# Wide groups beside the searches: the second half of the value columns shared between TensorE and VectorE

## The chip, the cores and the metric

The kernel runs on one core of a Trainium2 chip. The metric is the device time of one launch in microseconds (us), lower is better; it is given as the median of several runs. TensorE, VectorE, ScalarE, GpSimd and SyncE appear in the rows as PE, DVE, ACT, POOL and SP; PEld is TensorE's weight load.

## What is computed

One decoder block over 1024 tokens of 1024 columns, all in float32: attention and a short convolution, then a layer that picks single-neuron experts, then a final norm. The change touches only the weighted sum at the end of the expert layer:

```python
def chunk(xc):                      # 128 tokens; 8 such chunks
    q = (xc @ wq).reshape(PEER_CHUNK, PEER_HEADS, PEER_DK)
    s1 = jnp.einsum('thd,hnd->thn', q[..., :D_HALF], keys[0])
    s2 = jnp.einsum('thd,hnd->thn', q[..., D_HALF:], keys[1])
    v1, i1 = lax.top_k(s1, PEER_TOPK)
    v2, i2 = lax.top_k(s2, PEER_TOPK)
    ...
    best, pos = lax.top_k(cand, PEER_TOPK)
    idx = jnp.take_along_axis(cand_idx, pos, axis=-1)      # 8 heads x 16 experts per token
    g = jax.nn.softmax(best, axis=-1)
    act = jax.nn.gelu(jnp.einsum('td,thkd->thk', xc, u_tab[idx]))
    return jnp.einsum('thk,thkd->td', g * act, v_tab[idx])
```

Each token has 128 experts. For each one a row of `u_tab` (1024 columns) is multiplied with the token, and the row of `v_tab` (1024 columns) is added with the resulting weight.

## The kernel before

**Chunks, groups, slots.** The 1024 tokens are 8 chunks of 128, one token per partition. The 128 experts of a chunk are worked off in 32 groups of 4 slots. A slot is one indirect DMA that fetches, for each of the 128 tokens, the `u` row and the `v` row of its expert, 8 KB per token and 1 MB per slot. The buffer `ring` has 8 slots, so two groups fit.

**The work on a group** goes round this loop:

- GpSimd copies the four index columns (`cur_idx`, L707) and issues the four gathers (L716), each when its slot is free.
- VectorE forms the four dot products (`dots`, L1113), the first two in part 0 and the last two in part 1.
- ScalarE applies gelu (L755); in part 2 VectorE multiplies with the softmax gate to get the four weights (`g_w`, L1122); ScalarE turns each weight into a diagonal matrix (`diag`, L759).
- The `v` rows are added up. TensorE multiplies `diag` with the first 512 columns into `vacc` (L938), for every slot. VectorE adds the other 512 columns into `acc` (L1133, `scalar_tensor_tensor`).
- A slot is free when both semaphores have counted it: `s_vp` (TensorE) and `s_vd` (VectorE).

**Narrow and wide groups.** In 41 narrow groups TensorE takes two slots only, and VectorE adds all 1024 columns of the other two. In 45 wide groups TensorE does both halves of every slot, the second into the bank `o_ps` (L942), and VectorE adds nothing: it raises `s_vd` by four right behind the weights (L1104). The wide groups are the last 7 of chunk 0, the last 16 of chunk 2 and the last 22 of chunk 5, the groups that stand beside the expert searches of the next batch of chunks. At the end of a chunk `final_sum` (L1371, L1373) waits for both semaphores and adds `o_ps` and `vacc` to `acc`.

**What else runs.** The attention, projections and searches of the next batch (`front` steps) are put between the parts of the groups by `timeline()`, a planner that works with a table of costs. Each engine walks the same line in order. In the wide groups the front steps are the searches: `pair_sums`, `top_pairs`, `gate_start`, `look_up` and `experts` on VectorE (L1277 to L1363), and the exponential and two `spread` copies on ScalarE (L883, L891), which also need another function table (L734). TensorE has no front step there. Chunks 6 and 7, which have no next batch, run plain groups with four slots on TensorE.

Of the kernel before, what the change touches and what calls it, by code (L numbers as in the profile page):

```python
# [20 lines left out]
ALU = mybir.AluOpType  # L21
# [21 lines left out]
GROUP = 4  # L43
# [3 lines left out]
RING = 2 * GROUP  # L47
PE_COLS = 512
PE_SLOTS_NARROW = 2
BANKS = 6  # L50
WSLOTS = 8
KEYS_STAY = 2
# [233 lines left out]
def batch_of(c):  # L286
    return next(i for i, b in enumerate(BATCHES) if c in b)
# [41 lines left out]
def build(nc, x, w_in, w_out, wq, keys, uv, cols_in, g_ffn, g_fin, out):  # L329
# [9 lines left out]
    for eng, name, *args in phases:  # L339
        for u in bank_uses(name, args):  # L340
            use_no[u] = len(use_no)
            pool_of = "att" if u[0] == "att" else "mix" if u[0] in ("sum", "out", "turn_xn") else "all"
            choice = {"all": range(BANKS), "att": range(2, BANKS), "mix": range(2)}[pool_of]
            bank_no[u] = choice[turns[pool_of] % len(choice)]
# [28 lines left out]
    with ExitStack() as ctx:  # L373
# [3 lines left out]
        def sem(name):  # L377
            return ctx.enter_context(nc.semaphore(name))
# [81 lines left out]
        vacc = ctx.enter_context(nc.psum_tensor("vacc", [P, PE_COLS], F32))  # L460
        banks = [ctx.enter_context(nc.psum_tensor(f"bank{i}", [P, 512], F32)) for i in range(BANKS)]
        o_ps = ctx.enter_context(nc.psum_tensor("o_ps", [P, 512], F32))
# [49 lines left out]
        s_vd = sem("s_vd")  # L512
# [19 lines left out]
        def is_wide(c, i, q):  # L532
            return c in wide_from and 2 * i + q >= wide_from[c]

        def pe_slots(c, i, q):

            return PE_SLOTS_NARROW if isinstance(i, int) and (c, 2 * i + q) in narrow else GROUP

        def diags_ahead(c, n, i, q):

            g = 2 * i + q if isinstance(i, int) else GROUPS
            return (n * 2 + q) * GROUP - (GROUP - PE_SLOTS_NARROW) * sum(1 for e in narrow if e < (c, g))

# [367 lines left out]
        def _(pe):  # L911
# [14 lines left out]
            def group(c, i, q, part, first, last):  # L926
                if part != 2:
                    return
                n = i + c * BODIES
                if first and c > 0:  # L930
                    pe.wait_ge(s_fsum, c)
                wide = is_wide(c, i, q)
                first_wide = wide and 2 * i + q == wide_from[c]
                if first_wide:
                    pe.wait_ge(s_gain, BATCHES[batch_of(c) + 1][-1] + 1)
                for s in range(pe_slots(c, i, q)):
                    pe.wait_ge(s_diag, diags_ahead(c, n, i, q) + s + 1)
                    ins = nc.tensor.matmul(vacc[:, :], diag[:, q, s, :], ring[:, q * GROUP + s, D:D + PE_COLS],  # L938
                                           start=first and s == 0, stop=last and s == GROUP - 1,
                                           skip_group_check=True)  # L940
                    if wide:
                        ins = nc.tensor.matmul(o_ps[:, :], diag[:, q, s, :], ring[:, q * GROUP + s, D + PE_COLS:2 * D],  # L942
                                               start=first_wide and s == 0, stop=last and s == GROUP - 1,
                                               skip_group_check=True)
                    ins.then_inc(s_vp, 1 if s + 1 < pe_slots(c, i, q) else GROUP - s)

# [126 lines left out]
            for c, first, count in gather_line(group, front, "pe"):  # L1073
                with pe.Fori(first, first + count) as i:
                    for q in range(2):
                        for part in range(PARTS):
                            group(c, i, q, part, False, False)
# [3 lines left out]
        def _(dve):  # L1081
# [15 lines left out]
            def group(c, i, q, part, first, last):  # L1097
                n = i + c * BODIES
                G = n * 2 + q
                sl = slice(q * GROUP, (q + 1) * GROUP)  # L1100
                if part == 2:
                    weights(c, i, q, G, sl)
                    if is_wide(c, i, q):
                        dve.sem_inc(s_vd, GROUP)  # L1104
                    else:
                        add_rows(c, G, q, first, pe_slots(c, i, q))
                    return
                if first and part == 0:
                    dve.wait_ge(s_chunk[c % 2], 32 * (c // 2 + 1))
                half = q * GROUP + part * GROUP // 2  # L1110
                for s in range(half, half + GROUP // 2):
                    dve.wait_ge(s_gat[s], (n + 1) * 16)
                    ins = nc.vector.tensor_tensor_reduce(out=ring[:, s, 0:D], in0=ring[:, s, 0:D],  # L1113
                                                         in1=xn[:, c % 2, :], scale=1.0, scalar=0.0, op0=ALU.mult,
                                                         op1=ALU.add, accum_out=dots[:, s:s + 1])
                if part == 0:
                    return
                ins.then_inc(s_dot, 1)

            def weights(c, i, q, G, sl):  # L1120
                dve.wait_ge(s_gge, G + 1)
                nc.vector.tensor_tensor(g_w[:, sl], g_ge[:, sl],  # L1122
                                        gate[:, c % KEEP, bass.ds(i * RING + q * GROUP, GROUP)], ALU.mult)\
                    .then_inc(s_gw, 1)

            def add_rows(c, G, q, first, by_pe):
                dve.wait_ge(s_gw, G + 1)
                for k in range(GROUP):
                    if not (first and c == 0 and k == 0):
                        dve.wait_ge(s_vd, G * GROUP + k)  # L1130
                    s = q * GROUP + k
                    lo = PE_COLS if k < by_pe else 0
                    nc.vector.scalar_tensor_tensor(out=acc[:, c % 2, lo:D], in0=ring[:, s, D + lo:2 * D],  # L1133
                                                   scalar=g_w[:, s:s + 1], in1=acc[:, c % 2, lo:D],
                                                   op0=ALU.mult, op1=ALU.add).then_inc(s_vd, 1)

            def front(name, args):
                if name == "gate_h":
# [244 lines left out]
            for c, first, count in gather_line(group, front, "dve"):  # L1383
                with dve.Fori(first, first + count) as i:
                    for q in range(2):
                        for part in range(PARTS):
                            group(c, i, q, part, False, False)
# [32 lines left out]
```

## Time and profile before

| | before |
|---|---|
| median of 3 runs | 3310.59 us (3310.36 to 3325.57) |
| profiled execution | 3309.24 us, its span 3307.5 us |
| PE busy | 2376.0 us, 72% |
| DVE busy | 2463.9 us, 74% |
| POOL busy | 1372.8 us, 42% |
| ACT busy | 908.8 us, 27% |
| DMA | 1212.75 MB, mean 367 GB/s |

Busy time is the sum of an engine's instructions; the share is taken over the whole span, so it mixes stages with different limits. A stretch is a window of the span in microseconds from its start. The wide groups are the stretches 564 to 642 (chunk 0), 1312 to 1491 (chunk 2) and 2369 to 2611 (chunk 5). One 128x512 product in float32 stands as two MATMUL records (passes). A wait is idle time of an engine, put down to what ended it; the chain of waits follows the work that ended last back to the start.

### The profile page before, as it was taken

The numbers are of one execution on the slowest core, as the hardware profiler recorded it, in microseconds if no ns is written. First come the engines' busy times: TensorE is split into PE (matmuls) and PEld (weight loads), VectorE is DVE, ScalarE is ACT, GpSimd is POOL, SyncE is SP. The second block draws the span as 40 slices with busy tenths as digits, with TensorE's granted clock in tenths as the row PEclk, the third lists the DMA queues.
The fourth block names the chain that finished last, engine by engine and source line by source line (L and its number), as shares of the span: only waits on it lengthen the run. The fifth ranks groups of instructions, "written<-read, shape, count | busy, mean of one in ns | idle before, by whom it ended". The sixth has DMA issues, their size and how long they took to land.

```text
span 3307.5 us, 27587 instructions
## 1 busy us (share of the span) xinstructions
PE 2376.0 (72%) x7364; PEld 1293.4 (39%) x7364; DVE 2463.9 (74%) x5342; ACT 908.8 (27%) x2063; POOL 1372.8 (42%) x1296
## 2 busy tenths in 40 slices
PE   8669896689888795776878877677577555554554
PEld 7547463256554352333544433244233222221221
DVE  1665779867898699776678887689865577777776
ACT  2132512421665111232116644212111211111111
POOL 0132333333444333444444544444444355554553
PEclk9879998899889897887989899888798777777777
DMA  6879698899888998999999999999999999999997
GB/s 229 331 300 354 259 381 340 337 383 408 342 333 336 361 387 331 368 369 372 418 419 367 395 371 371 404 419 402 367 382 373 366 396 398 398 397 387 391 403 320
DMA packets 185029, 1212.75 MB, mean 367 GB/s; under 512 B 20672, under 2 KB 20672, under 8 KB 53440
## 3 DMA queue, kind: packets, MB, share of 16 engines
q0 software_dynamic: 147456, 1073.81, 81.4%
q1 hardware_dynamic: 37440, 137.40, 10.8%
q8 instruction: 56, 0.92, 0.1%
q14 instruction: 77, 0.63, 0.0%
HBM read 1198.54 MB, written 12.58 MB: 366 GB/s over the span
## 4 chain that ended last, share of the span: by engine, by line
PE 30%; DMA 25%; DVE 22%; issue 14%; ACT 6%; POOL 2%; SPq 0%; POOLq 0%; DVEq 0%; ACTq 0%
DMA ring<-in_uv,cur_idx 22%; PE vacc L938 12%; DVE ring L1113 9%; PE bank L976 6%; DVE acc L1133 4%; PE bank L1044 3%; POOL ring L716 2%; PE o_ps L942 2%; DMA xn<-in_final_norm_g 1%; ACT L734 1%; PE bank L972 1%; ACT diag L759 1%; DVE lt L1250 1%; DVE ocT L1260 1%; PE bank L987 1%
## 5 line engine op out<-in xcount | busy, mean ns | idle before, releaser
L938 PE MATMUL vacc<-ring,diag 128*128 128x512 f32 x1884 | 1175.3, 766 | 827.3 <-ACT diag L759 826.8
L716 POOL DMA_INDIRECT ring<-in_uv,cur_idx x1024 | 1219.6, 1191 | 957.6 <-PE vacc L938 342.8
L1113 DVE CUSTOM_DVE_ANT_0 ring<-ring,xn 128x1024 f32<-128x1024 f32 x1024 | 1223.3, 1221 | 431.8 <-DMA ring<-in_uv,cur_idx 426.8
L938 PEld LDWEIGHTS vacc<-ring,diag 128*128 128x128 f32 x1884 | 442.9, 247 | 1454.5 <-ACT diag L759 951.4
L1133 DVE SCALAR_TENSOR_TENSOR acc<-ring,g_w,acc 128x512 f32<-128x512 f32 (+1 forms) x844 | 678.3, 804 | 35.2
L755 ACT ACTIVATE g_ge<-dots 128x4 f32<-128x4 f32 x256 | 52.5, 205 | 1852.7 <-DVE dots L1113 1843.5
L707 POOL COPY cur_idx<-idx 128x4 uint32<-128x4 uint32 (+1 forms) x256 | 151.1, 590 | 947.8 <-DVE acc L1133 765.3
L759 ACT ACTIVATE diag<-ident,g_w 128x128 f32<-128x128 f32 x942 | 302.8, 390 | 79.5 <-DVE g_w L1122 79.5
L976 PE MATMUL bank<-hT,wpool 128*128 128x256 f32 (+2 forms) x1280 | 285.0, 382 | 1.4 <-ACT hT L786 1.4
L976 PEld LDWEIGHTS bank<-hT,wpool 128*128 128x128 f32 x1280 | 219.7, 192 | 69.6 <-issue 12.9
L1055 PE MATMUL bank<-hT,wpool 128*128 128x256 f32 (+2 forms) x1024 | 235.9, 386 | 2.2 <-ACT hT L868 2.2
L734 ACT ACT_TABLE_LOAD x163 | 209.1, 1283 | 3.7 <-PEq L1398 0.8
L942 PE MATMUL o_ps<-ring,diag 128*128 128x512 f32 x360 | 207.2, 660 | 0.0
L1055 PEld LDWEIGHTS bank<-hT,wpool 128*128 128x128 f32 x1024 | 176.8, 196 | 46.6 <-ACT hT L868 3.0
L942 PEld LDWEIGHTS o_ps<-ring,diag 128*128 128x128 f32 x360 | 78.1, 217 | 105.5 <-issue 105.5
L1122 DVE TENSOR_TENSOR g_w<-g_ge,gate 128x4 f32<-128x4 f32 x256 | 41.2, 161 | 100.6 <-ACT g_ge L755 100.2
L1003 PE MATMUL bank<-rs,neg_one 128*128 128x512 f32 x112 | 68.1, 692 | 37.9 <-DVE rs L1202 28.2
L987 PEld LDWEIGHTS bank<-qT,kT 64*128 64x128 f32 x576 | 73.0, 197 | 54.2 <-issue 48.8
L987 PE MATMUL bank<-qT,kT 64*128 64x128 f32 x576 | 86.4, 295 | 2.2 <-ACT ab L837 2.2
L1113 DVE DVE_READ_ACCUMULATOR2_ANT dots<- 128x1 f32 x1024 | 83.4, 81 | 0.0
L1005 PE MATMUL bank<-lb,neg_tri 128*128 128x512 f32 x144 | 81.7, 652 | 0.0
L1021 PE MATMUL o_ps<-ab,vN 128*64 128x128 f32 x576 | 78.3, 281 | 0.6 <-ACT ab L837 0.6
(129 smaller groups left out, 1574.0 us busy)
## 6 DMA issues: line engine op xcount, KB each, us to landing
wpool<-in_w_in SPq DMA_DIRECT2D x96, 512.0 KB
wpool<-in_peer_wq SPq DMA_DIRECT2D x64, 512.0 KB
wpool<-in_w_out SPq DMA_DIRECT2D x32, 512.0 KB
ring<-in_uv,cur_idx POOLq DMA_INDIRECT x1024
xb<-in_x SPq DMA_DIRECT2D x15, 512.0 KB
x_scratch<-xb SPq DMA_DIRECT2D x8, 512.0 KB
xn_scratch<-xb SPq DMA_DIRECT2D x8, 512.0 KB
xn<-xn_scratch SPq DMA_DIRECT2D x8, 512.0 KB
```

The costliest lines, as they stand in the source:

```text
L707: nc.gpsimd.tensor_copy(cur_idx[:, sl], idx[:, c % KEEP, bass.ds(i * RING + q * GROUP, GROUP)])\
L716: nc.gpsimd.indirect_dma_start(ring[:, s, :], None, uv, bass.IndirectOffsetOnAxis(ap=cur_idx[:, s:s + 1], axis=0))\
L734: nc.scalar.preload_act_table_set(name)
L759: nc.scalar.activation(diag[:, q, s, :], ident[:, :], ACT.Copy, scale=g_w[:, q * GROUP + s:q * GROUP + s + 1]).then_inc(s_diag, 1)
L938: ins = nc.tensor.matmul(vacc[:, :], diag[:, q, s, :], ring[:, q * GROUP + s, D:D + PE_COLS], start=first and s == 0, stop=last and s == G ...
L942: ins = nc.tensor.matmul(o_ps[:, :], diag[:, q, s, :], ring[:, q * GROUP + s, D + PE_COLS:2 * D], start=first_wide and s == 0, stop=last a ...
L976: ins = nc.tensor.matmul(b[:, 0:T], w[:, k * P:(k + 1) * P], hT[:, k, 0:T], start=k == 0, stop=k == KD - 1)
L987: ins = nc.tensor.matmul(b[:, i * P:(i + 1) * P], kT[rows, i, kb * P:(kb + 1) * P], qT[rows, i, span(c)], start=i == 0, stop=False, skip_g ...
L1044: ins = nc.tensor.matmul(b[:, :], src[:, j, span(c)], w[:, n * 512:(n + 1) * 512], start=j == 0, stop=j == JW - 1)
L1055: ins = nc.tensor.matmul(b[:, 0:T], w[:, k * P:(k + 1) * P], hT[:, k, 0:T], start=k == 0, stop=k == KD - 1)
L1113: ins = nc.vector.tensor_tensor_reduce(out=ring[:, s, 0:D], in0=ring[:, s, 0:D], in1=xn[:, c % 2, :], scale=1.0, scalar=0.0, op0=ALU.mult, ...
L1133: nc.vector.scalar_tensor_tensor(out=acc[:, c % 2, lo:D], in0=ring[:, s, D + lo:2 * D], scalar=g_w[:, s:s + 1], in1=acc[:, c % 2, lo:D], o ...
```

## The change

In a wide group TensorE does the second half only for slots 2 and 3. VectorE adds the second half of slots 0 and 1 with two `scalar_tensor_tensor` of 512 columns behind the weights. The second of them raises `s_vd` by three, so that the slots 2 and 3, of which VectorE adds nothing, are counted with it. The product into `o_ps` that opens its sum is now that of slot 2 of the first wide group. Narrow and plain groups keep their code.

```diff
+DVE_SLOTS_WIDE = 2
...
-                    if wide:
+                    if wide and s >= DVE_SLOTS_WIDE:
                         ins = nc.tensor.matmul(o_ps[:, :], diag[:, q, s, :], ring[:, q * GROUP + s, D + PE_COLS:2 * D],
-                                               start=first_wide and s == 0, stop=last and s == GROUP - 1,
+                                               start=first_wide and s == DVE_SLOTS_WIDE, stop=last and s == GROUP - 1,
...
                     weights(c, i, q, G, sl)
-                    if is_wide(c, i, q):
-                        dve.sem_inc(s_vd, GROUP)
-                    else:
-                        add_rows(c, G, q, first, pe_slots(c, i, q))
+                    add_rows(c, G, q, first, pe_slots(c, i, q), DVE_SLOTS_WIDE if is_wide(c, i, q) else GROUP)
...
-            def add_rows(c, G, q, first, by_pe):
+            def add_rows(c, G, q, first, by_pe, by_dve):
                 dve.wait_ge(s_gw, G + 1)
-                for k in range(GROUP):
+                for k in range(by_dve):
                     if not (first and c == 0 and k == 0):
                         dve.wait_ge(s_vd, G * GROUP + k)
...
-                                                   op0=ALU.mult, op1=ALU.add).then_inc(s_vd, 1)
+                                                   op0=ALU.mult, op1=ALU.add).then_inc(s_vd, 1 if k + 1 < by_dve else GROUP - k)
```

TensorE, the first wide groups of chunk 0. Each row is one product (two passes in the trace). Before, the two halves of each slot alternate:

```order
L938 MATMUL vacc<-ring,diag 128x512 [waits s_diag,s_gain]
L942 MATMUL o_ps<-ring,diag 128x512
L938 MATMUL vacc<-ring,diag 128x512 [waits s_diag]
L942 MATMUL o_ps<-ring,diag 128x512
L938 MATMUL vacc<-ring,diag 128x512 [waits s_diag]
L942 MATMUL o_ps<-ring,diag 128x512
```

The same place in the changed kernel, whose line numbers here are one higher:

```order
L939 MATMUL vacc<-ring,diag 128x512 [waits s_diag,s_gain]
L939 MATMUL vacc<-ring,diag 128x512 [waits s_diag] x2
L943 MATMUL o_ps<-ring,diag 128x512
L939 MATMUL vacc<-ring,diag 128x512 [waits s_diag]
L943 MATMUL o_ps<-ring,diag 128x512
```

A group has six products where it had eight, and the products of slots 0 and 1 stand directly behind one another.

VectorE, second wide group of chunk 0: the last dot product, the weights, and the look-up of a search behind them. Before:

```order
L1113 ISA ring,dots<-ring,xn 128x1024 [waits s_gat7]
L1113 ISA dots 128x1
L1122 TENSOR_TENSOR g_w<-g_ge,gate 128x4 [waits s_gge]
L1332 TENSOR_TENSOR hT<-hT,iota 128x2048 [waits s_spread]
L1336 TENSOR_TENSOR hT<-hT,srch 128x2048 [waits s_tk]
```

And now, with line numbers two lower:

```order
L1111 ISA ring,dots<-ring,xn 128x1024 [waits s_gat7]
L1111 ISA dots 128x1
L1120 TENSOR_TENSOR g_w<-g_ge,gate 128x4 [waits s_gge]
L1131 SCALAR_TENSOR_TENSOR acc<-ring,g_w,acc 128x512 [waits s_vd,s_gw]
L1131 SCALAR_TENSOR_TENSOR acc<-ring,g_w,acc 128x512 [waits s_vd]
L1330 TENSOR_TENSOR hT<-hT,iota 128x2048 [waits s_spread]
L1334 TENSOR_TENSOR hT<-hT,srch 128x2048 [waits s_tk]
```

The two additions stand between the weights and whatever VectorE does next, a search step here, the dot products of the next group elsewhere. GpSimd's order is unchanged; its index copy and gathers wait for `s_vd`, which is now raised by these additions.

## Rows read from the trace of the kernel before

**Rows 1.** The page: busy time, share of the span and instructions of each engine.
```profile
PE 2376.0 (72%) x7364; PEld 1293.4 (39%) x7364; DVE 2463.9 (74%) x5342; ACT 908.8 (27%) x2063; POOL 1372.8 (42%) x1296
```

**Rows 2.** Busy time by stretch: the three wide ones, then the plain chunks.
```profile
core 0: us, PE busy (x) PEld busy (x) DVE busy (x) ACT busy (x) POOL busy (x), PEclk, DMA share, GB/s
564.00:642.00 78.00, 58.62 (x120) 24.43 (x118) 68.75 (x219) 28.89 (x53) 29.86 (x34) 0.87 0.87 335
1312.00:1491.00 179.00, 131.28 (x256) 54.05 (x254) 137.77 (x400) 55.99 (x113) 79.07 (x78) 0.86 0.93 366
2369.00:2611.00 242.00, 181.36 (x351) 74.54 (x350) 148.05 (x373) 49.92 (x125) 105.85 (x108) 0.86 0.94 373
2625.00:3290.00 665.00, 351.38 (x496) 135.58 (x496) 494.05 (x810) 100.44 (x322) 342.09 (x307) 0.74 0.98 395
```

**Rows 3.** The page, costliest groups of instructions: the products of the second half.
```profile
L942 PE MATMUL o_ps<-ring,diag 128*128 128x512 f32 x360 | 207.2, 660 | 0.0
```

**Rows 4.** VectorE's waits in the wide stretch of chunk 0 (us, times, longest).
```profile
DVE g_w L1122 <- ACT g_ge L755: 4.1, 6, 1.3
DVE acc L1371 <- PE o_ps L942: 2.6, 1, 2.6
```

**Rows 5.** VectorE's waits in the wide stretch of chunk 2.
```profile
DVE ring L1113 <- DMA ring<-in_uv,cur_idx: 20.2, 21, 1.6
DVE hT L1332 <- ACT hT L891: 7.4, 4, 2.8
DVE acc L1371 <- PE o_ps L942: 6.9, 1, 6.9
```

**Rows 6.** VectorE's waits in the wide stretch of chunk 5.
```profile
DVE ring L1113 <- DMA ring<-in_uv,cur_idx: 78.4, 59, 4.0
DVE acc L1371 <- PE o_ps L942: 9.2, 1, 9.2
```

**Rows 7.** Timeline of a plain group in chunk 6: start, us, instruction.
```profile
2906.64 0.16 DVE L1122 TENSOR_TENSOR g_w<-g_ge,gate 128x4 f32<-128x4 f32 x1 [0.38 <-ACT g_ge L755]
...
2906.93 3.11 DVE L1133 SCALAR_TENSOR_TENSOR acc<-ring,g_w,acc 128x512 f32<-128x512 f32 x4
...
2909.96 1.22 DVE L1113 CUSTOM_DVE_ANT_0 ring<-ring,xn 128x1024 f32<-128x1024 f32 x1
...
2910.17 1.84 POOL L716 DMA_INDIRECT ring<-in_uv,cur_idx  x1 [1.66 <-DVE acc L1133]
```

**Rows 8.** VectorE's timeline behind the weights of a wide group, chunk 0.
```profile
576.56 0.16 DVE L1122 TENSOR_TENSOR g_w<-g_ge,gate 128x4 f32<-128x4 f32 x1 [0.27 <-ACT g_ge L755]
576.68 0.50 DVE L1289 MAX8 srch<-hT 128x8 f32<-128x136 f32 x2
```

**Rows 9.** PE's timeline of two wide groups, chunk 5; x2 is two passes.
```profile
2436.77 2.07 PE L938 MATMUL vacc<-ring,diag 128*128 128x512 f32 x2 [5.41 <-ACT diag L759]
...
2443.67 1.02 PE L942 MATMUL o_ps<-ring,diag 128*128 128x512 f32 x2
...
2445.38 1.02 PE L942 MATMUL o_ps<-ring,diag 128*128 128x512 f32 x2
2446.67 1.13 PE L938 MATMUL vacc<-ring,diag 128*128 128x512 f32 x2 [0.27 <-issue]
...
2452.78 1.02 PE L942 MATMUL o_ps<-ring,diag 128*128 128x512 f32 x2
```

**Rows 10.** POOL's timeline of the first of these groups: its first and last gather.
```profile
2441.36 0.96 POOL L716 DMA_INDIRECT ring<-in_uv,cur_idx  x1 [4.88 <-PE o_ps L942]
...
2447.20 0.94 POOL L716 DMA_INDIRECT ring<-in_uv,cur_idx  x1 [0.65 <-issue]
```

**Rows 11.** DVE's timeline: the weights of that group.
```profile
2436.12 0.16 DVE L1122 TENSOR_TENSOR g_w<-g_ge,gate 128x4 f32<-128x4 f32 x1 [0.27 <-ACT g_ge L755]
```

**Rows 12.** The index copy: chunk 5's wide stretch, then chunks 6 and 7.
```profile
L707 POOL COPY cur_idx<-idx x21: 183/191/1219, 2379.7 to 2601.8; 128x4 uint32<-128x4 uint32 x21
...
L707 POOL COPY cur_idx<-idx x61: 191/657/692, 2627.4 to 3270.9; 128x4 uint32 x55, 128x4 uint32<-128x4 uint32 x6
```

## The prediction

> **What bounds the kernel now.** I read the page's busy times first [rows 1]: TensorE is busy 72% of the span, VectorE 74%. Neither says what bounds a wide group, so I went on to the busy times by stretch [rows 2]. The reader is to see three different limits there. In chunk 0's wide stretch VectorE is busy 68.75 of 78 us (88%) and the DMA engines 0.87. In chunk 2's it is 137.77 of 179 us (77%), with the DMA at 0.93. In chunk 5's it is 148.05 of 242 us (61%), with the DMA at 0.94. The plain chunks 6 and 7 show how far the DMA goes: 0.98.
>
> Then I read VectorE's waits in each stretch, since the change gives VectorE work. In chunk 0 it waits 4.1 us for gelu and 2.6 us for TensorE at the end [rows 4]; nothing else is left to hide work in, so VectorE is the bound. In chunk 2 it waits 20.2 us for gathers, 7.4 us for ScalarE's spread copies and 6.9 us for TensorE in `final_sum` [rows 5]. In chunk 5 it waits 78.4 us for gathers and 9.2 us for TensorE [rows 6]: there the ring of gathers is the bound, and VectorE has room.
>
> What holds the ring up is read from the timelines of one pair of groups in chunk 5. The weights of the first are formed at 2436.12 [rows 11]; TensorE starts its 16 passes at 2436.77 and the last ends at 2445.38 + 1.02 = 2446.40 [rows 9]; GpSimd's gathers into the freed slots start between 2441.36 and 2447.20 [rows 10]. So a slot stays taken 5.2 to 11.1 us after the weights, and most of that is TensorE. VectorE frees its side at once.
>
> **What the change takes from TensorE.** Two of eight products per group. Over 45 groups these are 90 of the 180 products into `o_ps`, half of 207.2 us, so 104 us less busy time [rows 3]. This alone brings nothing: it counts through slots that come free earlier and through `final_sum`. In the pair above the twelfth pass (the last of the third slot now) ends at 2443.67 + 1.02 = 2444.69, against 2446.40 for the sixteenth [rows 9]: the last slot is free 1.71 us earlier. The first slot needs two passes instead of four. A plain group has exactly that condition, and its first gather starts at 2910.17, 3.53 us behind the weights of 2906.64 [rows 7], against 2441.36 - 2436.12 = 5.24 us in the wide group [rows 10, 11]: again 1.71 us.
>
> The clock could take part of it back. The burst that begins after 5.41 us of idle time needs 9.63 us for its 16 passes, the one that begins 0.27 us after the last needs 2452.78 + 1.02 - 2446.67 = 7.13 us [rows 9]: a start at the lower clock costs 2.5 us. With bursts of 12 passes the idle time ahead of the second grows from 0.27 to about 2446.67 - 2444.69 = 1.98 us. That lies between 0.27 us (fast start) and 5.41 us (slow start), nearer to the fast one. I take it as fast, and keep the slow one for the range.
>
> **What the change gives VectorE.** Two additions of 512 columns and a wait for the weights' own write. In the plain group four additions start at 2906.93 and the next instruction at 2909.96, so one takes 3.03 / 4 = 0.76 us; from the start of the weights to the first addition it is 0.29 us [rows 7], where a wide group now goes on after 576.68 - 576.56 = 0.12 us [rows 8]. One wide group costs VectorE 0.17 + 2 x 0.76 = 1.69 us; 45 of them cost 76 us. The additions stand in front of the next dot products or the next search step, so all of VectorE's queue moves behind them; those who wait for that are ScalarE (gelu, spread copies) and, through the weights of the next group, TensorE and the ring.
>
> GpSimd's index copy now waits for the first addition instead of a signal right behind the weights. The plain group has the same wait and still gets its first gather out at 3.53 us, which is the number taken above, so this costs nothing more.
>
> **The sum, stretch by stretch.**
>
> Chunk 0, 7 groups: 7 x 1.69 = 11.8 us, all on the path, as VectorE is the bound. At the end `final_sum` waits 2.6 us for TensorE; TensorE is there 1.71 us earlier and VectorE 1.69 us later, together more than 2.6, so this wait goes. +11.8 - 2.6 = +9.2 us.
>
> Chunk 2, 16 groups: 16 x 1.69 = 27.0 us of VectorE. Against it stand the 6.9 us wait in `final_sum`, which shrinks by 1.71 + 1.69 = 3.4 us, the 7.4 us wait for the spread copies (four waits, the additions of 1.69 us stand right in front of some; I take 3.5 us as hidden, between 0 and 4 x 1.69 = 6.8), and the 20.2 us for gathers. The longest single one of these is 1.6 us [rows 5], and each group's slots are issued 1.7 us earlier while VectorE arrives 1.69 us later, so most go. I take three quarters, 15 us. 27.0 - 3.4 - 3.5 - 15 = +5.1 us. The bounds: all gather waits and 6.8 us of the others hidden gives 27.0 - 3.4 - 6.8 - 20.2 = -3.4 us; half the gather waits and none of the others gives 27.0 - 3.4 - 10.1 = +13.5 us.
>
> Chunk 5, 22 groups: VectorE gets 22 x 1.69 = 37.2 us, less than half of its 78.4 us of gather waits, so I count that as hidden there. The gain is what the ring gets from earlier slots, and its end is the DMA: at 0.98 instead of 0.94 the 242 us become 232.1, -9.9 us; `final_sum` could add -3.4. I take -6 us for both, since a search on VectorE still delays the dot products of some groups, and those then wait longer by the additions.
>
> Sum: 9.2 + 5.1 - 6 = +8.3 us on the profiled execution of 3309.24 us: 3317.5 us. That execution lies 1.35 us below the median of 3310.59, so the forecast for the median is 3319 us. With about 0.5% (16.5 us) as what a measurement of this kernel can tell from no change, this is no change.
>
> **The rivals.**
>
> A, the ring was the bound in chunks 2 and 5, and both give their best: 9.2 - 3.4 - 9.9 - 3.4 = -7.5 us, so 3303 us. For it: a DMA share of 0.93 and 0.94 where 0.98 is possible, and 1.71 us per slot in both the first and the last slot. Against it: VectorE's work in chunk 2 plus 27 us is 165 of 179 us.
>
> B, the other side: VectorE's delay goes round the ring. A group whose dot products come late frees its slots late, the gathers two groups on land late, and VectorE waits for them again, so its gather waits do not shrink enough. Half of chunk 5's additions then show: 37.2 / 2 = 18.6 us, and chunk 2 is at its upper bound of 13.5: 9.2 + 13.5 + 18.6 = +41.3 us, 3352 us. It decides from this point on: the two stretches break even with chunk 0 when the gather waits (98.6 us together) fall by 76 - 2.6 - 6.8 - 3.5 = 63 us; the forecast has them fall by 15 + 37.2 - 3.4 + 6 = 55 us, this rival by 10 + 15 = 25 us. Against it: TensorE gives back as much per group as VectorE takes.
>
> C, GpSimd is held by VectorE's additions. In chunks 6 and 7, where additions follow every group's weights, the index copy takes 657 ns in the median; in chunk 5's wide groups, without them, 191 ns, though up to 1219 ns [rows 12]. If that comes on top of the wait for the slot in the 38 groups of chunks 2 and 5, it costs 38 x 0.47 = 18 us: 3319 + 18 = 3337 us. The Trainium skill, "SBUF — State Buffer", section "Who interferes with whom", has a rule of this kind: a VectorE instruction with two inputs in SBUF gets in the way of a GpSimd instruction that reads SBUF. The additions have two such inputs and the copy reads one. By that rule the trace agrees. Against this rival: in the plain group the first gather starts 1.01 us after the second pass would end, which is the usual step from TensorE to GpSimd, so the copy hides.
>
> That the change does not do what it says is ruled out by the two orders shown ahead: half of the second-half products are gone, and the additions are there.
>
> **How the numbers follow.** The forecast has 60%, A 18%, B 12%, C 10%. The forecast's own bounds, with each unknown at its ends one at a time: 3310 (chunk 2 at -3.4) to 3328 (chunk 2 at +13.5). The range takes in A and C and leaves out most of B and the rare full sum of all gains: 3299 to 3339 us. Slower by over 0.5% means above 3327: B, C and the uppermost part of the forecast, 21%. Faster by over 0.5% means below 3294: only if the searches gain more than the DMA share lets me see, 6%. Within 0.5%: 73%.
>
> **What the changed profile would show.** The products into `o_ps` at 180 passes, and 90 more additions of 512 columns at 0.75 us. The wide stretch of chunk 0 longer by some 9 us, with VectorE's wait in its `final_sum` gone. Chunk 2's stretch longer by some 5 us with gather waits near 5 us instead of 20.2, and VectorE busy over 85%. Chunk 5's shorter by some 6 us, with a DMA share of 0.96 or more and gather waits near 40 us instead of 78.4. The first gather of a wide group about 3.5 us behind its weights instead of 5.2. What would make the prediction wrong: gather waits that stay above 50 us in chunk 5 (rival B), index copies of 0.66 us with first gathers later than 3.6 us behind the weights (rival C), or a stretch of chunk 0 that grows by less than 5 us, which would mean that VectorE is not its bound.

## The result

| | before | changed |
|---|---|---|
| median | 3312.2 us (3310.0 to 3325.57, 9 runs) | 3301.94 us (3293.25 to 3310.96, 9 runs) |
| ratio | 1 | 0.9969, 95% interval 0.9954 to 0.9984 |
| profiled execution | 3309.24 us, span 3307.5 | 3309.47 us, span 3307.7 |

The change makes the kernel 0.3% faster, some 10 us: less than the 0.5% named as the limit, but beyond its interval, and the forecast was 8 us the other way. The two profiled executions are equally long, so they do not show where the 10 us are; their stretches do show what each wide stretch gained or lost.

The page of the changed kernel, busy time and the products of the second half [rows 1, 3]:

```profile
PE 2338.4 (71%) x7184; PEld 1272.5 (38%) x7184; DVE 2527.6 (76%) x5432; ACT 909.0 (27%) x2063; POOL 1377.0 (42%) x1296
...
L943 PE MATMUL o_ps<-ring,diag 128*128 128x512 f32 x180 | 95.5, 613 | 0.0
```

180 passes are left of 360, and VectorE has 90 instructions more. TensorE's busy time fell by 38 us only, not by the 104 us that half of its products would be worth. The next rows show most of the reason: in the three wide stretches it fell by 50 us, as the remaining products take longer at a lower clock. Outside them, with the same code, this execution is busy for 13 us more than the one before.

To compare stretches of equal work I take them from the weights of the first wide group to the weights of the first group of the next chunk. Busy time by stretch in the kernel before, chunks 0, 2 and 5:

```profile
core 0: us, PE busy (x) PEld busy (x) DVE busy (x) ACT busy (x) POOL busy (x), PEclk, DMA share, GB/s
562.70:647.50 84.80, 59.41 (x120) 24.93 (x120) 75.29 (x228) 30.23 (x58) 31.95 (x35) 0.86 0.88 341
1310.70:1497.30 186.60, 131.88 (x256) 54.55 (x256) 144.96 (x419) 57.27 (x117) 80.97 (x81) 0.86 0.93 367
2367.10:2617.30 250.20, 182.72 (x352) 75.25 (x352) 155.27 (x386) 51.39 (x130) 108.23 (x110) 0.85 0.94 372
```

The same three in the changed kernel, same columns:

```profile
560.10:655.80 95.70, 54.52 (x92) 22.37 (x92) 85.36 (x242) 30.22 (x58) 32.42 (x35) 0.75 0.84 320
1317.50:1503.20 185.70, 115.71 (x192) 46.04 (x192) 166.78 (x450) 57.27 (x117) 84.78 (x81) 0.79 0.95 369
2375.00:2613.20 238.20, 153.36 (x264) 61.29 (x264) 186.00 (x431) 51.40 (x130) 110.59 (x110) 0.81 0.97 393
```

Chunk 0 is 10.9 us longer, chunk 2 is 0.8 us shorter and chunk 5 is 12.1 us shorter. The three together give -2 us in this pair; the rest of the span varies by more than that from one execution to the next (below). TensorE's granted clock falls from 0.86, 0.86 and 0.85 of full speed to 0.75, 0.79 and 0.81.

VectorE's waits in the changed kernel's three wide stretches, in the order chunk 0, chunk 2, chunk 5 (the answers to [rows 4 to 6]; us, times, longest):

```profile
DVE g_w L1120 <- ACT g_ge L756: 5.0, 7, 1.3
DVE acc L1369 <- PE o_ps L943: 2.4, 1, 2.4
...
DVE acc L1369 <- PE o_ps L943: 5.9, 1, 5.9
DVE g_w L1120 <- ACT g_ge L756: 4.8, 14, 1.3
DVE hT L1330 <- ACT hT L892: 2.3, 2, 1.2
DVE ring L1111 <- DMA ring<-in_uv,cur_idx: 0.2, 1, 0.2
...
DVE ring L1111 <- DMA ring<-in_uv,cur_idx: 35.8, 33, 2.2
DVE acc L1369 <- PE o_ps L943: 5.9, 1, 5.9
```

In chunk 2 VectorE does not wait for gathers any more, 0.2 us instead of 20.2. In chunk 5 it waits 35.8 instead of 78.4. The waits in `final_sum` are 2.4, 5.9 and 5.9 us instead of 2.6, 6.9 and 9.2.

One wide group of chunk 5, VectorE's timeline from the weights on, against [rows 7, 8]:

```profile
2418.67 0.16 DVE L1120 TENSOR_TENSOR g_w<-g_ge,gate 128x4 f32<-128x4 f32 x1 [0.27 <-ACT g_ge L756]
2418.87 1.62 DVE L1131 SCALAR_TENSOR_TENSOR acc<-ring,g_w,acc 128x512 f32<-128x512 f32 x2
2420.41 0.20 DVE L1356 TENSOR_REDUCE gs<-srch 128x4 f32<-128x64 f32 x1
```

And GpSimd's timeline of the same group, against [rows 10]:

```profile
2419.76 0.18 POOL L708 COPY cur_idx<-idx 128x4 uint32<-128x4 uint32 x1 [2.98 <-DVE acc L1131]
2422.20 0.96 POOL L717 DMA_INDIRECT ring<-in_uv,cur_idx  x1 [2.25 <-PE vacc L939]
...
2427.20 1.98 POOL L717 DMA_INDIRECT ring<-in_uv,cur_idx  x1 [0.30 <-issue]
```

The next instruction follows the weights after 1.74 us (0.12 before, so 1.62 more). The first gather starts 2422.20 - 2418.67 = 3.53 us behind the weights, as forecast, the last 8.53 us instead of 11.1. These are two single groups. Over the 22 wide groups of chunk 5 the first gather's distance fell from 4.83 to 3.55 us in the mean and the last one's from 10.3 to 9.0, both by 1.3 us.

### The profile page after: what moved, and what is told of

Read it like the earlier page. It is cut to its first block, busy times and chain, and to the rows that moved or that the text cites. A ratio compares the mean times of both kernels' runs of the same rounds, so it can differ in the third digit from the quotient of the medians.

```text
span 3307.7 us, 27362 instructions
## 1 busy us (share of the span) xinstructions
PE 2338.4 (71%) x7184; PEld 1272.5 (38%) x7184; DVE 2527.6 (76%) x5432; ACT 909.0 (27%) x2063; POOL 1377.0 (42%) x1296
## 4 chain that ended last, share of the span: by engine, by line
PE 30%; DMA 29%; DVE 26%; ACT 6%; issue 5%; POOL 3%; POOLq 0%; SPq 0%; DVEq 0%; ACTq 0%
DMA ring<-in_uv,cur_idx 27%; PE vacc L939 14%; DVE ring L1111 11%; PE bank L977 6%; DVE acc L1131 5%; POOL ring L717 3%; PE bank L1045 3%; DMA xn<-in_final_norm_g 1%; ACT L735 1%; PE bank L973 1%; ACT diag L760 1%; DVE lt L1248 1%; DVE ocT L1258 1%; PE bank L1004 1%; PE bank L1006 1%
## 5 line engine op out<-in xcount | busy, mean ns | idle before, releaser
L939 PE MATMUL vacc<-ring,diag 128*128 128x512 f32 x1884 | 1215.8, 799 | 871.5 <-ACT diag L760 871.1
L939 PEld LDWEIGHTS vacc<-ring,diag 128*128 128x128 f32 x1884 | 460.9, 257 | 1533.5 <-ACT diag L760 1025.1
L1131 DVE SCALAR_TENSOR_TENSOR acc<-ring,g_w,acc 128x512 f32<-128x512 f32 (+1 forms) x934 | 746.4, 799 | 41.8 <-DVE g_w L1120 0.3
L943 PE MATMUL o_ps<-ring,diag 128*128 128x512 f32 x180 | 95.5, 613 | 0.0
L1022 PE MATMUL o_ps<-ab,vN 128*64 128x128 f32 x576 | 78.4, 281 | 0.7 <-ACT ab L838 0.7
L1022 PEld LDWEIGHTS o_ps<-ab,vN 128*64 128x64 f32 x576 | 62.0, 138 | 41.4 <-issue 37.7
```

The source lines that it names most:

```text
L1022: ins = nc.tensor.matmul(o_ps[half * DH:(half + 1) * DH, i * P:(i + 1) * P], vN[:, kb, h * DH:(h + 1) * DH], ab[:, att_no[m] % 2, i * P:(i ...
```

## The experiments

Most variants need the number of VectorE's slots per chunk. They are the changed kernel with this edit and other numbers in the table:

```diff
-DVE_SLOTS_WIDE = 2
+DVE_SLOTS_WIDE = {0: 2, 2: 0, 5: 0}
...
-                    if wide and s >= DVE_SLOTS_WIDE:
+                    if wide and s >= DVE_SLOTS_WIDE[c]:
...
-                    add_rows(c, G, q, first, pe_slots(c, i, q), DVE_SLOTS_WIDE if is_wide(c, i, q) else GROUP)
+                    by_dve = DVE_SLOTS_WIDE[c] if is_wide(c, i, q) else GROUP
+                    if by_dve == 0:
+                        dve.sem_inc(s_vd, GROUP)
+                    else:
+                        add_rows(c, G, q, first, pe_slots(c, i, q), by_dve)
```

All results, with the length of the three stretches (weights to weights) in each profiled execution, one for each kernel. A ratio is against runs of the kernel before on the same chip, whose medians in the three sets of experiments were 3307.61, 3308.17 and 3307.62 us. The ratios are not those of the medians, which differ from them by up to 4 us, so both are given.

| run | slots on VectorE in chunks 0, 2, 5 | median, us (runs) | ratio | 95% interval | chunk 0 | chunk 2 | chunk 5 |
|---|---|---|---|---|---|---|---|
| before | 0, 0, 0 | 3312.2 (9) | | | 84.8 | 186.5 | 250.3 |
| changed | 2, 2, 2 | 3301.94 (9) | 0.9969 | 0.9954 to 0.9984 | 95.7 | 185.7 | 238.1 |
| e7_after_again | 2, 2, 2 | 3299.19 (11) | 0.9967 | 0.9953 to 0.9980 | 95.8 | 185.2 | 238.2 |
| e1_only_c0 | 2, 0, 0 | 3311.96 (12) | 1.0011 | 0.9996 to 1.0025 | 93.4 | 187.9 | 252.3 |
| e12_c0_again | 2, 0, 0 | 3321.86 (7) | 1.0047 | 1.0030 to 1.0064 | 94.5 | 186.8 | 254.7 |
| e2_only_c2 | 0, 2, 0 | 3306.77 (12) | 0.9989 | 0.9975 to 1.0004 | 84.8 | 187.3 | 251.8 |
| e3_only_c5 | 0, 0, 2 | 3295.25 (9) | 0.9952 | 0.9933 to 0.9971 | 84.8 | 190.7 | 241.1 |
| e4_c2_c5 | 0, 2, 2 | 3294.11 (11) | 0.9956 | 0.9940 to 0.9972 | 84.9 | 186.7 | 237.1 |
| e11_c2_c5_again | 0, 2, 2 | 3295.1 (12) | 0.9967 | 0.9953 to 0.9981 | 84.8 | 185.2 | 239.5 |
| e10_c2_one | 0, 1, 2 | 3290.4 (6) | 0.9946 | 0.9925 to 0.9967 | 85.3 | 185.8 | 237.5 |
| e9_c5_one | 0, 2, 1 | 3299.49 (10) | 0.9969 | 0.9954 to 0.9984 | 84.9 | 186.8 | 242.2 |
| e8_c5_three | 0, 2, 3 | 3296.93 (6) | 0.9961 | 0.9943 to 0.9979 | 85.3 | 187.6 | 241.6 |
| e5_pe_part | TensorE's part alone | 3286.47 (4) | 0.9932 | 0.9915 to 0.9949 | 84.8 | 181.3 | 233.7 |
| e6_dve_part | VectorE's part alone | 3322.76 (10) | 1.0033 | 1.0019 to 1.0046 | 94.5 | 189.1 | 250.9 |

**One stretch at a time.** Theory 1 was that each stretch follows its own bound and that they add up; the rival, that the gain belongs to the kernel as a whole.

e1_only_c0:

> The two additions on VectorE in the 7 wide groups of chunk 0 only; chunks 2 and 5 as before. Theory 1 (each stretch follows its own bound and the stretches add up; chunk 0 is bound by VectorE): the stretch grows by 9 to 11 us as it did in the changed kernel, median near 3321 to 3323. Theory 2 (the 10 us gained come from the kernel as a whole, by earlier slots, also here): no longer than before, 3312 or less.

e2_only_c2:

> The change in the 16 wide groups of chunk 2 only. Theory 1 (as the traces show: the gather waits of 20.2 us go entirely): -1 us, median 3310 to 3312, gather waits under 1 us, VectorE busy about 90% of the stretch. Theory of the prediction: +5 us, gather waits near 5 us, 3317.

e3_only_c5:

> The change in the 22 wide groups of chunk 5 only. Theory 1: -12 us as in the changed kernel's trace, median near 3300, DMA share 0.97 in the stretch. Theory of the prediction: -6 us, 3306.

e4_c2_c5:

> The change in chunks 2 and 5, chunk 0 as before. Theory 1: -1 - 12 = -13 us, median near 3299, so some 10 us faster than the changed kernel would be by the same sum (-2 us). Theory 2 (chunk 0 also gains, or the stretches do not add): no faster than the changed kernel's 3302.

The busy times of chunk 0's stretch in e1_only_c0 and of chunk 5's in e3_only_c5, same columns as above:

```profile
562.90:656.30 93.40, 52.02 (x92) 21.25 (x92) 85.38 (x242) 30.25 (x59) 32.76 (x35) 0.77 0.83 316
```

```profile
2368.90:2610.00 241.10, 153.98 (x264) 61.22 (x264) 186.14 (x430) 51.40 (x130) 114.27 (x110) 0.81 0.97 388
```

In chunks 0 and 5 a stretch does alone what it does in the changed kernel: the edited one moves, the other stays. Over all profiles in which a stretch was or was not edited the means are, for two slots against none: chunk 0, 94.8 against 85.0 us (+10); chunk 2, 186.4 against 188.0 (-1.6); chunk 5, 238.6 against 252.3 (-13.7). The -1.6 us of chunk 2 lie inside its scatter: with its code as before it took 186.5 to 190.7 us, the longest in e3_only_c5, so the traces show only that it does not grow by the 5 us of the forecast. The timings, by their ratios and with 3308 us as base, gave +3.6 us for e1_only_c0, -3.6 for e2_only_c2 and -15.9 for e3_only_c5; by their medians +4.4, -0.8 and -12.4. Only e3_only_c5 is clear of no change. The interval of e1_only_c0 ends below the 10 us of the traces, and its median, 3312 us, missed the 3321 to 3323 that theory 1 expected.

**Chunk 0 and the whole once more, side by side.**

> The change in chunk 0 only, once more. The traces say +10 us (1.003), the first timing said +3.6 us with an interval of -1.3 to +8.3. Theory 1: the two timings together lie near +7 us or more. Theory 2: they stay near +3.6 us.

> The changed kernel once more, beside the next one. Theory 1 (the three stretches add: about +10, -2 and -13 us): -5 us against before, a ratio near 0.9985. Theory 2 (the change gives something outside the wide stretches too): -10 us again, 0.997.

> The version with chunks 2 and 5 changed and chunk 0 as before, once more. Theory 1: -15 us against before (0.9955) and 10 us faster than the changed kernel beside it. Theory 2 (chunk 0's cost of 9 to 11 us in the traces is partly given back elsewhere): less than 5 us faster than the changed kernel.

e12_c0_again gave +15.5 us, so both timings of chunk 0 together lie at +9.6 us, where the traces are. But it is the same kernel as e1_only_c0, timed on another chip, and the two intervals, -1.3 to +8.3 us and +9.9 to +21.2, do not meet: from one set to the next the uncertainty is larger than an interval says. The timed parts add up to +9.6 - 3.6 - 15.9 = -9.9 us, against -10.3 and -10.9 us for the changed kernel; by the medians it is +9.3 - 0.8 - 12.4 = -3.9 against -10.3 and -8.4. Each part carries 5 to 6 us to either side, so the timings fit a sum of the stretches without proving one. e7_after_again itself came where its theory 2 had put it, at 0.997 and not at 0.9985, so a part outside the wide stretches is not ruled out. Whether leaving chunk 0 as it was helps is not clear either: the two timings of that version are -14.6 and -10.9 us, and the second is no better than the changed kernel beside it (0.9967 both; 4 us by the medians), as theory 2 of e11_c2_c5_again had it. The 10 us of chunk 0 are in every trace and in the two timings of e1_only_c0 and e12_c0_again together; in the direct comparison they do not show.

**TensorE's part and VectorE's part apart.** In e5_pe_part VectorE's line is

```diff
-                    add_rows(c, G, q, first, pe_slots(c, i, q), DVE_SLOTS_WIDE if is_wide(c, i, q) else GROUP)
+                    if is_wide(c, i, q):
+                        dve.sem_inc(s_vd, GROUP)
+                    else:
+                        add_rows(c, G, q, first, pe_slots(c, i, q), GROUP)
```

and in e6_dve_part TensorE keeps `if wide:` and `s == 0`, with the additions in place.

> TensorE's part alone, in all three wide stretches: the products of the second half are left out for slots 0 and 1, and VectorE adds nothing there, so these two slots' second half is missing from the sum. Theory 1 (chunk 0 is bound by VectorE, chunk 2 by VectorE and the ring together, chunk 5 by the ring): chunk 0 -2 to -3 us at its final sum, chunk 2 -10 us or more, chunk 5 -12 to -14 us; total near -25 us. Theory 2 (the DMA engines are at their end in chunk 5 already): chunk 5 -6 us at most.

> VectorE's part alone: TensorE keeps all eight products, and VectorE makes the two additions per wide group too, so the second half of slots 0 and 1 is added twice. Theory 1 (VectorE's additions are hidden in the gather waits of chunk 5 and partly of chunk 2, and do not delay the ring there): chunk 0 +10 us, chunk 2 +8 us, chunk 5 within 2 us of before. Theory 2 (rival B of the prediction, the delay goes round the ring): chunk 5 +15 us or more.

Busy times of the three stretches in e5_pe_part:

```profile
564.10:648.80 84.70, 50.97 (x92) 20.86 (x92) 75.16 (x228) 30.21 (x58) 34.70 (x35) 0.78 0.88 353
1310.60:1491.80 181.20, 114.13 (x192) 45.36 (x192) 144.51 (x418) 57.27 (x117) 82.89 (x81) 0.80 0.96 381
2358.60:2592.20 233.60, 152.67 (x264) 60.78 (x264) 155.15 (x386) 51.39 (x130) 108.82 (x110) 0.81 0.98 400
```

and in e6_dve_part:

```profile
563.30:657.80 94.50, 60.71 (x120) 25.35 (x120) 85.48 (x243) 30.30 (x58) 33.46 (x35) 0.83 0.80 313
1321.90:1511.00 189.10, 131.90 (x256) 54.03 (x256) 167.04 (x450) 57.29 (x117) 81.14 (x81) 0.87 0.93 364
2381.60:2632.50 250.90, 180.11 (x352) 74.02 (x352) 186.29 (x430) 51.40 (x131) 110.93 (x110) 0.87 0.95 373
```

VectorE's wait for gathers in chunk 5, first of e5_pe_part, then of e6_dve_part:

```profile
DVE ring L1114 <- DMA ring<-in_uv,cur_idx: 63.7, 57, 2.5
```

```profile
DVE ring L1111 <- DMA ring<-in_uv,cur_idx: 46.5, 38, 3.1
```

This is the plainest reading of the case, from one profiled execution of each. Against the means of unedited stretches (85.0, 188.0, 252.3), TensorE's part gives 0, -6.7 and -18.6 us, and VectorE's part +9.5, +1.1 and -1.4 us. In chunk 5 VectorE's additions alone cost nothing: its gather waits shrink from 78.4 to 46.5 us, by 31.9, while its busy time grows by 31.0. In chunk 2 they cost next to nothing. In chunk 0 they cost nearly all of their 11 us. Rival B, the delay that goes round the ring, is refuted in its size: its 15 us and more in chunk 5 did not appear. But the additions do cost something once TensorE's part has made the ring faster: both parts together give chunk 5 238.6 us where TensorE's part alone gives 233.7, and chunk 2 186.4 where it gives 181.3, some 5 us in each.

Not all of this was expected. Theory 1 of e5_pe_part had -2 to -3 us in chunk 0, at least -10 in chunk 2 and -12 to -14 in chunk 5; 0, -6.7 and -18.6 came. Theory 1 of e6_dve_part had +8 us in chunk 2, and +1.1 came. The timings of the two parts, -22.5 and +10.9 us, add up to -11.6, near the changed kernel's -10.3 and -10.9.

**How many slots.**

> Chunk 0 as before, two slots on VectorE in chunk 2, one in chunk 5. Theory 1: about half to three quarters of chunk 5's gain, 3297 to 3301. If the first slot's earlier release is what counts, all of it, 3294.

> Chunk 0 as before, two slots on VectorE in chunk 2, three in chunk 5. Theory 1 (chunk 5 is at the DMA's end once the ring is freed, with 36 us of VectorE's gather waits left against 22 x 0.76 = 17 us more additions): within 3 us of the version with two slots there, 3291 to 3297. Theory 2 (every product moved off TensorE still gains): another -5 us.

> Chunk 0 as before, one slot on VectorE in chunk 2, two in chunk 5. Theory 1 (in chunk 2 the ring's gain of 5 us and VectorE's added 27 us meet at about one slot): chunk 2 at 183 to 186 us instead of 187, total 1 to 3 us below the version with two slots. Theory 2: VectorE is the bound of chunk 2 already with one slot: no difference.

In chunk 5 one slot gives 242.2 us, two 238.6 and three 241.6: the first slot brings 10 of the 13.7 us, the third brings nothing more. Both medians, 3299.5 us for one slot and 3296.9 for three, lie where theory 1 had them. The row of chunk 5 in e8_c5_three:

```profile
2362.80:2604.50 241.70, 136.24 (x220) 53.30 (x220) 201.32 (x453) 51.51 (x130) 121.59 (x110) 0.80 0.97 386
```

TensorE is down to 136 us, and VectorE is at 201 of 242 us with 24.4 us of gather waits left. So it is near its own end, and its searches probably delay the dot products; no run shows that by itself. In chunk 2, one slot (185.8 us) is as good as two (186.4): theory 1 of e10_c2_one expected 183 to 186 us, and between the two nothing can be told. VectorE waits for gathers again there,

```profile
DVE ring L1115 <- DMA ring<-in_uv,cur_idx: 9.8, 11, 1.5
```

so one slot leaves it between its two limits. e10_c2_one has the lowest median of the complete kernels, 3290.4 us (0.9946, from 6 runs), but its interval overlaps those of e3_only_c5 and e4_c2_c5.

## Why the prediction missed

The time, 3302 us, lies inside the range, but the forecast was 3319 us and on the wrong side of no change. Two terms of the sum failed, both the same way: in chunk 5 the ceiling of the ring and what it was cut down by (-6 us, measured -13.7), and in chunk 2 the share of the gather waits that goes (+5.1 us, measured -1.6). The frame of the sum held: it put the point of no change at 63 us less of gather waits, with 55 as the forecast, and in the profiled pair they fell by 98.6 - 36.0 = 62.6 us, with -2 us for the three stretches. By its steps:

- **What bounds each stretch**: right for chunk 0 (VectorE) and chunk 5 (the ring, with TensorE's products as its longest part). TensorE's part alone gains 0 and 18.6 us there.
- **The price of the additions**: 1.69 us per group was forecast; the timeline shows 1.62 more behind the weights, 1.74 us in all, which is also the median of each of the three stretches. Right.
- **The earlier slots**: 1.71 us earlier for the first gather was forecast, 5.24 to 3.53 us; 3.53 us is the median of each stretch now. The 5.24 us of the group read was above the mean of the stretch, so the mean gain is 1.3 us. Right in kind, a little too large.
- **Chunk 0, +9.2 us**: +10 measured. The wait in `final_sum` was to vanish and stayed at 2.4 us. The last group's passes show it in TensorE's timeline of the changed kernel:

```profile
641.18 5.49 PE L939 MATMUL vacc<-ring,diag 128*128 128x512 f32 x6 [4.02 <-ACT diag L760]
...
648.63 1.02 PE L943 MATMUL o_ps<-ring,diag 128*128 128x512 f32 x2
```

  Twelve passes take 648.63 + 1.02 - 641.18 = 8.47 us, as they begin after 4.02 us of idle time and at the lower clock. A burst of 16 at the higher clock takes 7.13 us [rows 9]. The same last burst in e1_only_c0, then in e12_c0_again, which is the same kernel:

```profile
644.13 2.84 PE L939 MATMUL vacc<-ring,diag 128*128 128x512 f32 x6 [2.97 <-ACT diag L760]
```

```profile
643.25 4.10 PE L939 MATMUL vacc<-ring,diag 128*128 128x512 f32 x6 [2.98 <-ACT diag L760]
```

  After the same idle time the first begins at the higher clock and the second at the lower, 5.42 against 7.11 us for all twelve passes. VectorE then waits 0 and 1.0 us in `final_sum`, and the stretches are 93.4 and 94.5 us instead of 95.7. Without that wait the stretch takes 93.3 to 93.5 us in all four executions with the additions, 11.2 us more than the 82.2 before: the 11.8 us of the forecast were about right. The -2.6 us behind them was the term that failed, as it hangs on the clock of one burst, which differs between two executions of the same kernel.
- **Chunk 2, +5.1 us**: -1.6 measured. The term that was mis-sized is the share of the gather waits that goes. I took three quarters of 20.2 us; all but 0.2 us went. The argument for it stood in the text (no single wait longer than 1.6 us, each met by 1.7 us from either side) and would have given all of them. `final_sum` gave 1.0 us instead of 3.4, the spread copies 5.1 instead of 3.5, and VectorE's busy time grew by 21.8 us where 27.0 were priced.
- **Chunk 5, -6 us**: -13.7 measured, the largest miss. The step that failed first is the ceiling. I took it from the DMA's busy share, 0.94 to 0.98, as 9.9 us, with 3.4 us of the final sum 13.3, and cut that by 7.3 us for the searches that delay dot products. TensorE's part alone gave 18.6 us, 5.3 more than this ceiling, and VectorE's additions took back 4.9 us, not 7.3. The delay is real, then, but it comes off a larger gain. The busy share seems to count time in which the transfers run below their full rate (my reading of the two columns, no run shows the reason). The rate in the same rows [rows 2] was the better measure here: 373 GB/s against 395 in the plain chunks makes 242 x 373 / 395 = 228.5 us, 13.5 us less. The runs with two slots there reached 388 to 394 GB/s, and 400 in e5_pe_part, at shares of 0.97 to 0.98. In that run the stretch is 233.7 us with the same bytes.
- **The clock**: I took the second burst of a pair to stay fast after an idle time near 2 us. In chunk 5 that held in some pairs. In this one the second starts 1.56 us after the first and its passes take 5.42 us:

```profile
2460.32 2.84 PE L939 MATMUL vacc<-ring,diag 128*128 128x512 f32 x6 [1.56 <-ACT diag L760]
...
2464.72 1.02 PE L943 MATMUL o_ps<-ring,diag 128*128 128x512 f32 x2
```

  Over all it did not hold. Of the 45 bursts in the wide stretches 21 ran at the higher clock from end to end before, and 9 do now: 3, 8 and 10 before in chunks 0, 2 and 5, against 0, 2 and 7. Each of the others takes 1.4 to 3.1 us longer for its twelve passes. If it cost time, it worked against the two errors above; no run prices it.
- **The rivals**: A, the ring's best in both stretches, at 3303 us, is nearest to what came, with a chance of 18%; its terms were +9.2, -3.4 and -13.3 us against the +10, -1.6 and -13.7 of the traces. B is refuted in its size by e6_dve_part. C, GpSimd held by the additions, did not come: the index copies in chunk 5's wide groups stay short beside the additions, 185 ns in the median, and the first gather goes out at 3.53 us.

```profile
L708 POOL COPY cur_idx<-idx x22: 184/185/1199, 2376.1 to 2600.4; 128x4 uint32<-128x4 uint32 x22
```

  That is a matter of when the copy starts. In the group shown above it starts at 2419.76, 0.03 us behind the start of the second addition (2419.73 in the trace), and takes 0.18 us; 18 of the 22 copies are like it. In the plain group of [rows 7] it starts 0.14 us behind the second addition's start, and it ends 0.05 us behind that addition's end (2908.47):

```profile
2907.86 0.66 POOL L707 COPY cur_idx<-idx 128x4 uint32 x1 [3.10 <-DVE acc L1133]
```

  All 58 copies of chunks 6 and 7 that start beside an addition end 0.04 to 0.05 us behind it. The copies near 1.2 us in the wide groups before are of the same kind, beside a search step or a dot product, which have two inputs as well:

```profile
2457.90 1.23 DVE L1332 TENSOR_TENSOR hT<-hT,iota 128x2048 bf16<-128x2048 bf16 x1
2457.95 1.22 POOL L707 COPY cur_idx<-idx 128x4 uint32<-128x4 uint32 x1 [2.13 <-DVEq L1104]
```

  So the 657 ns are time in which the copy waits for VectorE's addition, and rival C had a real mechanism. With the rule of the Trainium skill ("SBUF — State Buffer", section "Who interferes with whom"), that a VectorE instruction with two inputs in SBUF gets in the way of a GpSimd instruction that reads SBUF, these rows agree. It cost nothing here because the copies start just as an addition does, and because, as in the plain groups, there is time until TensorE frees the first slot.
- **Slips in the working**: B and C alone are 22%, more than the 21% given for slower than 3327 us, and the forecast's upper bound is 3327 us, not 3328. By [rows 7, 9] the step from TensorE's second pass to the plain group's first gather is 2910.17 - 2907.30 - 2.07 = 0.80 us, not 1.01. None of them moves the forecast.

The misses in the two large terms lie on the same side. Where a wait had a mechanism that removes it, I counted it as partly removed, for caution, and these cautions added up to some 14 us, more than the forecast itself.

**What stays open.** The traces' means give +10 - 1.6 - 13.7 = -5.3 us, the timings -10.3 and -10.9 us with intervals that begin near -5. The part of the span behind the last wide stretch, with the same code in all versions, took between 680.6 and 695.0 us in the profiled executions. Everything outside the three wide stretches took 2770 to 2789 us, with no order by which stretch was edited. This goes with the rate of the gathers: over the same 500 us of chunks 6 and 7 (2700 to 3200) it was 393 GB/s in the execution with the longest end and 403 in the one with the shortest, again with the same code. Why it differs is not shown. Such a spread hides 5 us, and no run here says whether it is more than that.

## What to carry to other kernels

Look at each stretch for what it is short of, and let the work go there: the same edit cost 10 us where VectorE was 88% busy and gained 14 us where it waited a third of the time. For the ceiling of a ring of transfers look at the rate in GB/s of the best stretch beside its busy share: here the rate came closer, though it varied by 2% between executions and TensorE's part alone went past it. And when a change closes a wait from both sides by more than its longest single instance, count that wait as gone; in chunk 2 that held. A forecast within half a percent rests on the clock of single bursts too, and the same kernel gave both.

## What was not expected of the hardware

Taking a quarter of TensorE's passes away saved it less than that: in chunk 5 its busy time went from 182.7 to 153.4 us (16%), as its granted clock fell from 0.85 to 0.81 of full speed. An index copy of 0.18 us took 1.22 us when it started 0.05 us behind the start of a VectorE instruction with two inputs, as the rows above show, and stayed at 0.18 us when it started 0.03 us behind one. The same program, unchanged, timed 3296.5 to 3318.1 us over 31 runs on one chip, a spread of 0.65%, wider than the effect; the sign of chunk 0's part was clear only in the second timing.
